# First projection of a two-block layer in three rounded terms on the unnormed input, and attention in units of four heads with Fourier products between its steps

**Trace summary.** How to read it: one execution, slowest core, us unless ns; L and a number is a source line. 1 busy time by engine, 2 the same in 40 slices (tenths; PEclk the granted TensorE clock), 3 DMA queues, 4 the chain that set the end, 5 groups by cost and what they waited for, 6 DMA issues and landing times.

```text
span 2409.2 us, 20997 instructions
## 1 busy us (share of the span) xinstructions
PE 2174.2 (90%) x8594; PEld 1174.0 (49%) x8594; DVE 592.9 (25%) x888; ACT 483.8 (20%) x755; POOL 111.7 (5%) x124
## 2 busy tenths in 40 slices
PE   5999796998989898989898798998999989999998
PEld 2444643332333233323232444566655768887866
DVE  3203513010101010101010336511254432225224
ACT  1212511000000000000000314122123233324134
POOL 3420000000000000000000000031000000000000
PEclk9999797999999999999999799999999989999998
DMA  8203051999999999999999221101112212222330
GB/s 185 105 26 118 5 229 71 428 428 427 428 428 429 428 428 428 428 429 428 428 428 391 79 70 62 43 36 36 39 66 71 70 60 80 104 100 109 105 105 35
DMA packets 46477, 505.71 MB, mean 210 GB/s; under 512 B 6592, under 2 KB 6720, under 8 KB 11216
## 3 DMA queue, kind: packets, MB, share of 16 engines
q1 hardware_dynamic: 43984, 498.23, 50.9%
q0 software_dynamic: 2432, 6.61, 1.2%
HBM read 501.90 MB, written 2.10 MB: 209 GB/s over the span
## 4 chain that ended last, share of the span: by engine, by line
PE 73%; DMA 19%; DVE 4%; ACT 2%; issue 1%; POOL 0%; SPq 0%; ACTq 0%; DVEq 0%
DMA arena<-in_w_gu_dram 19%; PE bank L1861 10%; PE bank L1883 5%; PE bank L1646 5%; PE bank L618 5%; PE bank L500 4%; PE bank L761 3%; PE bank L762 3%; PE bank L763 3%; PE bank L525 3%; PE bank L1829 2%; PE bank L1792 2%; PE bank L786 2%; PE bank L788 2%; PE bank L787 2%; PE bank L1846 1%
## 5 line engine op out<-in xcount | busy, mean ns | idle before, releaser
L1861 PE MATMUL bank<-arena 128*64 128x512 f32 x2048 | 481.0, 626 | 85.1 <-DMA arena<-in_w_gu_dram 84.3
L1861 PEld LDWEIGHTS bank<-arena 128*64 128x64 f32 x2048 | 162.2, 144 | 374.0 <-issue 372.9
L1883 PE MATMUL bank<-arena 128*64 128x512 f32 x1024 | 232.3, 594 | 0.7 <-ACT arena L2341 0.6
L2167 DVE TENSOR_TENSOR arena<-arena,bank 128x256 f32<-128x256 f32 x64 | 27.0, 421 | 691.3 <-ACT arena L2337 691.3
L761 PE MATMUL bank<-input_rounded,weight_rest 128*128 128x512 f32 x352 | 141.1, 401 | 4.9 <-DVE weight_rest L1101 4.9
L1883 PEld LDWEIGHTS bank<-arena 128*64 128x64 f32 x1024 | 76.3, 137 | 141.2 <-issue 141.2
L762 PE MATMUL bank<-input_rest,weight_rounded 128*128 128x512 f32 x352 | 141.0, 401 | 0.0
L763 PE MATMUL bank<-input_rounded,weight_rounded 128*128 128x512 f32 x352 | 138.9, 394 | 0.0
L2337 ACT ACTIVATE arena<-bank 128x256 f32<-128x256 f32 x64 | 24.6, 384 | 561.6 <-PE bank L1861 561.6
L1646 PE MATMUL bank<-arena 128*128 128x512 f32 x256 | 113.1, 604 | 4.9 <-DVE arena L1962 4.9
L618 PE MATMUL bank<-arena 128*128 128x512 f32 x256 | 113.5, 595 | 0.0
(11 more groups left out here) (420 smaller groups left out, 2651.6 us busy)
## 6 DMA issues: line engine op xcount, KB each, us to landing
arena<-in_w_gu_dram SPq DMA_DIRECT2D x128, 2048.0 KB, 28.9
arena<-in_w_d_dram SPq DMA_DIRECT2D x64, 2048.0 KB, 25.2
arena<-in_wpack_dram SPq DMA_DIRECT2D x83, 1024.0 KB, 4.8
arena<-in_xT_dram SPq DMA_DIRECT2D x2, 1024.0 KB, 10.5
arena<-in_x_dram SPq DMA_DIRECT2D x1, 2048.0 KB, 9.7
out_dram<-arena SPq DMA_DIRECT2D x4, 512.0 KB, 2.6
arena<-in_rpbw_dram POOLq DMA_DIRECT2D x16, 96.0 KB, 21.8
arena<-in_cosm_dram POOLq DMA_DIRECT2D x1, 1024.0 KB, 6.0
```

What stands on the lines that cost most here:

```text
L1861: last = mm(ab[64 * x:64 * x + 64, :], xsT[:, k, 64 * x:64 * x + 64], w[x][:, k, :], start=k == 0, stop=k == KD - 1)
L1883: last = mm(bank[4 + n][64 * x:64 * x + 64, :], hidT[c % 2][:, P * t + 64 * x:P * t + 64 * x + 64], w[:, x, t, 512 * n:512 * n + 512], sta ...
```

**Starting point.**

| what | us |
|---|---|
| median of three runs | 2413.7 |
| profiled execution, its own time | 2411.04 |
| profiled execution, span | 2409.2 |
| TensorE busy in it | 2174.2 |
| VectorE / ScalarE / GpSimd busy | 592.9 / 483.8 / 111.7 |
| first projection's first product starts | 34.93 |
| forward Fourier products start | 181.20 |
| product with `w_out` starts | 301.25 |

**Task.**

```python
h = rms_norm(x, norm1_g)
proj = h @ w_in                                   # 1024 -> 2560
hy_in, q, k, v, pool_in = split(proj, [768, 1280, 1792, 2304])
filt = hyena_filter(L, ...)                       # small network, two sines
y_hy = hyena_mixer(hy_in, ...)                    # short convolution, then a long one by FFT
y_na = neighbourhood_attention(q, k, v, rpb)      # 8 heads of 64, 8 rows x 16 columns of a 64-wide grid
y_pool = pool_mixer(pool_in, pool_w, pool_scale)
mixed = concat([rms_norm(y_hy, g[:256]), rms_norm(y_na, g[256:768]), rms_norm(y_pool, g[768:])])
x = x + mixed @ w_out
x = x + expert_choice_moe(rms_norm(x, norm2_g), ...)   # 16 experts
x = rms_norm(x, final_g)
# second block: gated delta rule, mLSTM, feed-forward, ple gate
```

**Patch.**

- The input comes in channel order and unnormed. ScalarE rounds input times gain, VectorE makes the rest; each weight chunk is rounded by ScalarE in two halves, with the rest by VectorE in the chunk's own place. Every projection tile is now three products a step: rounded by rounded, rounded weight by input rest, weight rest by rounded input.
- The sum of squares is made by ScalarE's squares, GpSimd's seven additions and one product with ones; VectorE multiplies by the reciprocal root as it takes each tile out of PSUM.
- The values are projected with channels on partitions, as the other tiles, and turned by 28 transposes into seven token tiles; the copy of the input in column order and the DMAs between the value tiles are gone.
- Queries are kept without zero padding, and the scores contract 64 rows. A unit of attention has four heads (8 units), its scores in two banks; bias and maximum are one instruction each over 1024 elements.
- Forward Fourier products stand between the steps of units 0 to 2, inverse ones between those of 3 to 6.
- The first half of the product with `w_out` is split by mixer, and the parts of the pool and Fourier mixers come ahead of the turning of the heads.
- The residual input is loaded after the last unit of the attention.

```diff
+        two_banks = ctx.enter_context(nc.psum_tensor("bank67", [P, 1024], F32))
+        bank += [two_banks[:, 0:512], two_banks[:, 512:1024]]
...
-        qz = view(B + 17920, NH, L)
+        qT = view(B + 17920, 4, L)
+        xraw = view(B + 17920, KD, L)
+        xsq = view(B + 22016, KD, L)
+        norm = view(B + 8704, 512)
+        xlo = [rounded(f"first_rest{k}", 512 * k, L) for k in range(KD)]
+        phi = [rounded("first_weight0", B + 3072, WCH), rounded("first_weight1", B + 19968, WCH)]
+        vT = [view(B + 5120, L), view(B + 5632, L), view(B + 6144, L), view(B + 9216, L)]
...
+        sc = [view(1024 * i, 1024) for i in range(2)]
+        pt = [view(2048 + 1024 * i, 1024) for i in range(2)]
+        fbank = [bank[3], bank[4], bank[5]]
...
-            xT = A["xT"].rearrange("(k p) t -> p k t", p=P)
-            sp.dma_start(hT[:, 0:4, :], xT[:, 0:4]).then_inc(S("xT_in0"), 16)
-            sp.dma_start(view(8192, 3 * P + P), A["consts"]).then_inc(S("cols_in"), 16)
-            sp.dma_start(hT[:, 4:8, :], xT[:, 4:8]).then_inc(S("xT_in1"), 16)
             sp.dma_start(cols[:, 0:N_COLS], A["cols"]).then_inc(S("cols_in"), 16)
-            chunk(0)
-            chunk(1)
+            for h in range(2):
+                sp.dma_start(xraw[:, 4 * h:4 * h + 4, :].rearrange("p k t -> p (k t)"), A["xT"][:, 2048 * h:2048 * h + 2048])\
+                    .then_inc(S(f"xT_in{h}"), 16)
+                chunk(h)
+            sp.dma_start(view(8192, 3 * P + P), A["consts"]).then_inc(S("consts_in"), 16)
...
-            sp.wait_ge(S("proj_filled"), 20)
-            sp.dma_start(x_res, A["x"].rearrange("(i p) d -> p i d", p=P)).then_inc(S("x_in"), 16)
-            for i in range(3):
-                sp.wait_ge(S("proj_copied"), 16 + i + 2)
-                sp.dma_start(vb_[0:64, i, :], va[64:P, i, :]).then_inc(S("vb_in"), 16)
-                sp.dma_start(vb_[64:P, i, :], va[0:64, i + 1, :]).then_inc(S("vb_in"), 16)
...
+            sp.wait_ge(S("pv_filled"), nth("pv_filled", 8))
+            sp.dma_start(x_res, A["x"].rearrange("(i p) d -> p i d", p=P)).then_inc(S("x_in"), 16)
...
+            for k in range(1, KD):
+                pool.wait_ge(S("xsq_made"), nth("xsq_made", k + 1))
+                if k > 1:
+                    own.wait()
+                own(pool.tensor_tensor(out=xsq[:, 0, :], in0=xsq[:, 0, :], in1=xsq[:, k, :], op=ALU.add))
+            own.wait()
+            pool.engine_nop().then_inc(S("xsq_added"), 1)
...
-            pool.wait_ge(S("hT_ready"), KD)
-            for j in range(NT):
-                src = hT.rearrange("p k (r c) -> p k c r", c=GW)[:, :, QC * j:QC * j + QC, :]
-                pool.tensor_copy(hperm[:, j, :].rearrange("p (k c r) -> p k c r", k=KD, r=ROWS), src)\
-                    .then_inc(S("hp_made"), 1)
...
+            def proj(u):
+                c, h = divmod(u, 2)
+                if u >= 4:
+                    pe.wait_ge(*((S("conv_done"), nth("conv_done", u - 3)) if u < 10 else (S("proj_out"), u - 9)))
+                wh = phi[c % 2].rearrange("p (k n) -> p k n", n=256)
+                wl = wlo[c % R].rearrange("p (k n) -> p k n", n=256)
+                b, m = bank[2 + u % 4][:, :], slice(P * h, P * h + P)
+                if h == 0:
+                    pe.wait_ge(S("pwhi_made"), 2 * c + 1)
+                for k in range(KD):
+                    if u == 0:
+                        pe.wait_ge(S("xhi_made"), nth("xhi_made", k + 1))
+                    if h == 0 and k == 4:
+                        pe.wait_ge(S("pwhi_made"), 2 * c + 2)
+                    mm(b, wh[:, k, m], hhi[k], start=k == 0, stop=False)
+                for k in range(KD):
+                    if u == 0:
+                        pe.wait_ge(S("xlo_made"), nth("xlo_made", k + 1))
+                    mm(b, wh[:, k, m], xlo[k], start=False, stop=False)
+                for k in range(KD):
+                    if h == 0 and k % 4 == 0:
+                        pe.wait_ge(S("pwlo_made"), 2 * c + k // 4 + 1)
+                    last = mm(b, wl[:, k, m], hhi[k], start=False, stop=k == KD - 1)
+                last.then_inc(S("proj_filled"), 1)
+            proj(0)
+            pe.wait_ge(S("consts_in"), 16)
+            pe.wait_ge(S("xsq_added"), 1)
+            mm(bank[0][:, :], ones, xsq[:, 0, :], start=True, stop=True).then_inc(S("sq1_summed"), 1)
+            proj(1)
...
+            for t in range(7):
+                at = P * t if t < 4 else P * (t - 4) + 64
+                if t == 0:
+                    pe.wait_ge(S("proj_out"), 14)
+                if t >= 4:
+                    pe.wait_ge(S("va_copied"), nth("va_copied", t - 3))
+                for m in range(4):
+                    last = turn(bank[t % 4][:, P * m:P * m + P], vT[m][:, at:at + P], ident)
+                last.then_inc(S("va_turned"), 1)
...
+            def scores(u):
+                j, half = divmod(u, 2)
+                if u:
+                    pe.wait_ge(S("s_made"), nth("s_made", u))
+                for q in range(2):
+                    m = 2 * half + q
+                    for hh in range(2):
+                        last = mm(bank[6 + hh][:, NKEY * q:NKEY * q + NKEY], qT[64 * hh:64 * hh + 64, m, P * j:P * j + P],
+                                  kT[64 * hh:64 * hh + 64, m, ROWS * KSTART[j]:ROWS * KSTART[j] + NKEY], start=True, stop=True)
+                last.then_inc(S("s_filled"), 1)
...
+            def weighted(u):
+                j, half = divmod(u, 2)
+                if half == 0 and j:
+                    pe.wait_ge(S("o_made"), j)
+                off = ROWS * KSTART[j]
+                for hh in range(2):
+                    pe.wait_ge(S("pt_copied"), 2 * u + hh + 1)
+                    for q in range(2):
+                        h = 2 * (2 * half + q) + hh
+                        for a in range(2):
+                            v = va[:, off // P + a, :] if off % P == 0 else vb_[:, off // P + a, :]
+                            at = 512 * hh + NKEY * q + P * a
+                            last = mm(bank[2][:, HD * h:HD * h + HD], pt[u % 2][:, at:at + P], v[:, HD * h:HD * h + HD],
+                                      start=a == 0, stop=a == 1)
+                last.then_inc(S("pv_filled"), 1)
...
+            scores(0)
+            pe.wait_ge(S("pooled_made"), 2)
+            pe.wait_ge(S("rows_in"), 48)
+            for m in range(2):
+                mm(bank[m][:, :], pwbd[:, m, :], pooled[:, m, :], start=True, stop=True)\
+                    .then_inc(S("pmix_filled"), 1)
             pe.wait_ge(S("four_in"), 32)
             pe.wait_ge(S("pq_made"), nth("pq_made", 2))
             pe.wait_ge(S("z_copied"), nth("z_copied", NT))
...
+            fourier(0, 0)
+            fourier(0, 1)
+            for u in range(8):
+                if u < 7:
+                    scores(u + 1)
+                if u < 3:
+                    fourier(u + 1, 0)
                 if u == 0:
                     pe.wait_ge(S("pmix_copied"), nth("pmix_copied", 2))
+                if u == 4:
                     pe.wait_ge(S("psq_made"), nth("psq_made", 2))
+                    pe.wait_ge(S("ywf_made"), NT)
                     channel_sums(1)
+                if u == 3:
+                    pe.wait_ge(S("sin_turned"), 3)
+                if 3 <= u < 7:
+                    inverse((u - 3) // 2, range(2 * ((u - 3) % 2), 2 * ((u - 3) % 2) + 2))
+                turn_weights(u)
+                if u < 3:
+                    fourier(u + 1, 1)
+                weighted(u)
+            pe.wait_ge(S("hsq_made"), nth("hsq_made", 2))
+            pe.wait_ge(S("hvar_made"), nth("hvar_made", 1))
+            channel_sums(0)
...
+            pe.wait_ge(S("mix_made"), 2)
+            pe.wait_ge(S("o_made"), NT)
+            for i in range(NT):
+                mixed_product(0, i, (6, 7))
+            pe.wait_ge(S("mix_made"), 4)
+            for i in range(NT):
+                mixed_product(0, i, (0, 1))
...
+            for i in range(NT):
+                mixed_product(0, i, range(2, 6)).then_inc(S("out1_filled"), 1)
+            for i in range(NT):
+                mixed_product(1, i, range(KD)).then_inc(S("out1_filled"), 1)
...
+            def first_rest(c, h):
+                dve.wait_ge(S("pwhi_made"), 2 * c + h + 1)
+                tt(out=first_half(wlo[c % R], h), in0=first_half(slot(c), h), in1=first_half(phi[c % 2], h), op=ALU.subtract)\
+                    .then_inc(S("pwlo_made"), 1)
+            dve.wait_ge(S("cols_in"), 16)
             for k in range(KD):
+                dve.wait_ge(S("xhi_made"), nth("xhi_made", k + 1))
+                stt(out=xlo[k], in0=xraw[:, k, :], scalar=col("norm1", k), in1=hhi[k], op0=ALU.mult, op1=ALU.subtract)\
+                    .then_inc(S("xlo_made"), 1)
+            for c in range(2):
+                for h in range(2):
+                    first_rest(c, h)
+            dve.wait_ge(S("sq1_summed"), nth("sq1_summed", 1))
```

(153 more changed lines are left out.)

504 lines of the change are left out of this document (181 added, 323 removed).

**Estimate beforehand.** TensorE was taken to bound the kernel before and after the change. Start 14, tiles 24, values -9, attention 20 and out projection 5 summed to 54 us saved, giving 2360 us, range 2338 to 2385.

**Outcome.** The kernel now needs 1.5% less time.

The median of four runs is 2377.03 us (2373.63 to 2377.68) against 2413.83 before: a ratio of 0.9847, 95% interval 0.983 to 0.9864, 36.8 us less. The time lies inside the forecast's range, 2338 to 2385; the forecast itself was 54 us less.

The account below looks back on a forecast made before the run.

Parts of the forecast that it names:

- The tile rate: First projection: three rounded terms cost 5.6 us a tile against 6.87 for an f32 tile; 19 tiles win 24 us.
- Rounding and evacuation fit under the 11.2 that TensorE needs: First projection: VectorE's rounding and evacuation, about 7 us a chunk, stay within TensorE's 11.2 us.
- The start: Before the second projection tile: input in by about 6 us, second tile at 27 instead of near 42, 14 us won.
- The turning of the values: After the values' projection: turning them back costs 28 transposes, 9 us lost.
- Fourier products between the steps fill the waits: Attention: Fourier products fill TensorE's waits between steps, so 120 us becomes 100, 20 us won.
- the quarter of `w_out` ahead of the norm: Out projection: a quarter of its 55 us runs before the attention's norm, the tail grows some 8; 5 us won.
- The way to slower: Attention: TensorE waits on VectorE and ScalarE, half clock holds throughout, adds some 90 us, ends at 2450; chance of slower 0.04.

**Why the prediction was right, and where it was short.**

**The main cause.** The kernel takes 36.8 us less because the work behind the first projection starts 21.0 us earlier (160.15 instead of 181.20) and the stretch from there to the end of the product with `w_out` is 15.9 us shorter (159.4 instead of 175.3); 29 and 25 had been forecast. The stages behind move along: the experts' last products come 36.9 us earlier. The first part is the three rounded terms, 13.6 us net by the traces, and the earlier start with the plain layout, 7.4; with one float32 product a step in place of the three the kernel took 2386.6 us, 9.6 more. The second part is the Fourier products between the attention's steps: with all of them ahead of the units the kernel took 2416.95 us, and nothing of the change's gain was left. The stretch was then 198.1 us long, 22.8 longer than before the change, and the products between the steps took 38.7 off that; with ScalarE's order repaired, as the next paragraph tells, it was 169.2 even without them. The scores over 64 rows, the split of the product with `w_out` and the later load of the residual input were not tried alone.

**What those products hide.** With nothing between its steps a unit of four heads is one serial chain in the changed order, since ScalarE makes the next unit's exponentials ahead of the copies that this unit waits for. Bare, a unit took 10.9 us at half clock, and seven took 81.7. With the Fourier products ahead and ScalarE's two steps swapped, a unit took 4.4 us at best, seven took 47.8 and the kernel 2383.4, 33.6 us less. So the filling is worth 40 us in this order and some 10 (2383.4 against 2373.8) once the copies come first; most of what the interleaving earned covers a wait that ScalarE's order makes. In the changed kernel itself, where the products cover that wait, the swap brought 3.2 us, which the scatter of the runs does not settle.

**The tile rate** was forecast as 5.6 us for three terms, from a later stage's 0.70 us a step, and came as 5.60 from the third tile on, but for the eleventh. Eighteen tiles won 22.9 us of the 24 that nineteen were to win, less what follows.

**"Rounding and evacuation fit under the 11.2 that TensorE needs"** held on the average, more closely than the 7 us a chunk that had been put (VectorE was busy for 16.4 of 20 us from 40 to 60 us, some 9 of 11.2), and failed at one place. Between the tenth and the eleventh tile VectorE makes the rests of a later weight chunk (3.2 us, behind a rounding that ScalarE can start only when the tenth tile is done) ahead of emptying the filter products that TensorE waits for: from one tile to the next it took 8.9 us, and 3.7 with float32 tiles, which have no rests. Some 2 of the 5 us are the clock: the filter's last products ran at 0.50 and the first term of the tile behind them at 0.61, while in the profile of the kernel with ScalarE's two steps swapped both ran at 1.00 behind a wait as long, and it took 6.95 us. The mean load of an engine did not show it, the order of its queue did.

**The start** was forecast as 14 us, with the second tile at 27 us, instead of near 42, behind seven additions of 1.27 us on GpSimd. This is the term with the largest shortfall ahead of the attention: the tile started at 33.90, and its first term took 3.41 us instead of 1.87, at a granted clock of 0.50. The second half of the input, which was to be in by about 6 us, came at 14.6, and the additions began only at 19.28. They ran 12.4 us, in place of 9.7 in the kernel with float32 tiles, which makes no rests: three of them took 2.07 to 2.29 us beside VectorE's subtractions, which make the rests, and two of the subtractions took 2.02 and 2.28 us in turn, where the median of all is 1.22. The Trainium skill, "SBUF — State Buffer", section "SBUF: two separate sides", says that the port pair which VectorE and GpSimd share is an exclusive lock and not a split of bandwidth, and that a VectorE operation with two inputs from SBUF can hold it against GpSimd; the trace agrees in so far as both slow down where they meet, and without those subtractions all seven additions took 1.26 to 1.27 us. With the product that sums the squares put behind the second tile the kernel took 2367.3 us, 9.7 less: the wait was one of TensorE's order, not of the norm. The 42 was a misreading as well: the first four tiles took 30.38 us before, as the first ran at a clock of 0.72 (34.90 to 44.50 us), so the second stood at 44.7, and the start won some 11 us.

**The turning of the values** was priced at 9 us and took 6.4, with the transposes of the filtered input in it (153.72 to 160.15).

**"Fourier products between the steps fill the waits"** and the quarter of `w_out` ahead of the norm were to bring that stretch, from the projection with its turned values to the end of `w_out`, from 175 us to 150; it came as 159.4. The mechanism held for the attention: TensorE came to the product with `w_out` after 97.8 us (160.15 to 257.98), where 100 had been said with the heads' norm in it. The other term failed: 5 us were to be won on the product with `w_out`, and from its first to its last part it took 61.6 us (257.98 to 319.55) instead of 55.2 before. The quarter that runs ahead (13.97 us) does not hide the whole of the norm's tail: 4.4 us remain for the heads' turning and copies, which no other product covers (271.95 to 276.38). And the waits are not filled everywhere: the last unit carries no inverse product, and its bias and maximum stand on VectorE behind a norm and a filtered half, so TensorE waited 7.2 us and ran what followed at lower clock (0.66 from 240 to 260 us). With bias and maximum of that unit moved ahead of the norm the kernel took 2367.0 us, 10.0 less.

**The way to slower** that was named, half the clock through the attention, is real: the kernel with the Fourier products ahead shows it for a good part of the units (granted clock 0.50 from 220 to 240 us, 0.60 from 240 to 260). The products between the steps kept it away up to 240 us.

The two large shortfalls, 9.7 and 10.0 us, are together a little more than the 17 us between forecast and measurement. Whether both fixes add up was not tried. The single profiled executions differ by 33.6 us and not 36.8: behind the experts the changed kernel's profile shows float32 products at lower clock in two places, from 1430 to 1440 us (0.82) and from 1460 to 1480 (0.88 and 0.95), which take 1.7 and 1.6 us longer. From the experts' last products to the end of the span pass 1086.7 to 1087.1 us in the four profiles that get there before 1290 us, the changed kernel's among them, and 1082.2 to 1084.2 in the four that get there later. So some 3 to 5 us of what is won ahead is lost again there; why the clock falls there is open.

**What to carry to other kernels.**

Before moving work into an engine's waits, ask what makes them: with nothing between the attention's steps one engine's order (next unit's exponentials ahead of this unit's copies) made 34 us of them, and a swap of two steps removed what the moved work only covered. When work is cut up and interleaved, price each in-order queue at the places where another engine waits for it, not by its mean load: a sum behind GpSimd, a filter behind VectorE's rests, a last unit behind a norm cost 10, 5 and 10 us (the 5 by the traces alone). A wait on TensorE can cost more than its length, when the products after it run at half clock: 6.2 us of waiting was worth 9.7, and 7.2 was worth 10.0; behind a wait of 3.3 to 3.4 us at the filter the clock fell in one profile and stayed up in another.

**What the runs showed of the hardware.**

The scores contract 64 rows now, and neighbouring products take the two halves of the array's rows. Four such products (eight records) take 1.06 us, while before two over 128 rows, half of them zeros, took 0.92; in the chain of waits of the changed kernel, then of the one before:

```profile
172.01 1.06 PE bank L1715 x8
```

```profile
242.94 0.92 PE bank L1724 x4
```

That is 0.8 us a unit of four heads, 6 us of TensorE's time in all, which the prediction had left out. The Trainium skill, "TensorE: Matmul & The Clock Gate", section "Part 3: Packing small matmuls — row/col tiling", says that products on different row groups run at the same time in the array; the trace agrees, with 1.74 times the rate for two halves. Each single record is no shorter (median 376 ns against 379).
